# Three of twelve conditioning units per layer moved from TensorE matmuls to VectorE row dot products

## The diff under test

`ADA_AT` loses its last three places (units 18, 20 and 28), so nine conditioning units per layer stay on TensorE. The other three are six blocks of 128 rows of the transposed weights (`ada_rows`, transposed on the host as `ada_t` was before) times two conditioning vectors, twelve row dot products on VectorE: `row 0` to `row 11`. They stand in the list behind units 31, 33, 35, 37 (two each), 40 (three) and 41 (one). Their weights come in three 1 MB loads into `ada_raw`. Both vectors are loaded again in each layer, broadcast over the partitions, and `row s` on ScalarE applies Silu to them behind unit 29. The last row is followed by the addition of the bias.

```diff
--- before.py
+++ after.py
@@ -49,14 +49,16 @@
 
 ADA_COL = 256
 SUM_COL = 384
-ADA_AT = (0, 2, 4, 6, 8, 10, 12, 14, 16, 18, 20, 28)
+ADA_AT = (0, 2, 4, 6, 8, 10, 12, 14, 16)
 PACK = len(ADA_AT)
 MOD_UNITS = 24
+ROW_UNITS = MOD_UNITS // DEPTH - PACK
+ROWS_AT = {31: (0, 1), 33: (2, 3), 35: (4, 5), 37: (6, 7), 40: (8, 9, 10), 41: (11,)}
 LATE_AT = {("up0", 3 + n): 8 + n for n in range(8)}
 LATE_AT.update({("down0", n): 16 + n // 2 if n % 2 else n // 2 for n in range(8)})
 LATE_AT.update({("up0", 11 + n): 20 + n // 2 if n % 2 else 4 + n // 2 for n in range(8)})
 LATE = tuple(LATE_AT.values())
-assert sorted(LATE) == list(range(MOD_UNITS)) and DEPTH * PACK == MOD_UNITS
+assert sorted(LATE) == list(range(MOD_UNITS))
 S_AT = 2 * (PACK - 1)
 AHEAD = 2
 
@@ -239,6 +241,9 @@
         if n >= 5 and n % 2 == 1:
             if 4 <= k - 1 < len(BATCHES):
                 order.append(("o low", k - 1))
+        if n == 29:
+            order.append(("row s",))
+        order.extend(("row", p) for p in ROWS_AT.get(n, ()))
         if n == 1:
             order += [("spread",), ("small",), ("rope", "qi")]
         if n == 2:
@@ -573,10 +578,11 @@
         rowsum = sb("rowsum", [P, 2, 4])
         rowinv = sb("rowinv", [P, 4])
         top8 = sb("top8", [P, 8])
-        at[0] += 448
+        at[0] += 448 + 224
         s_f = sb("s_f", [P, 2, KC])
         token_r = sb("token_r", [P, 2, 4])
         fg_gain = sb("fg_gain", [P, KC])
+        row_sum = sb("row_sum", [P, 2, 2 * ROW_UNITS])
         kept = at[0]
         used1 = at[0]
         at[0] = base
@@ -644,6 +650,8 @@
         late_all = sb("late_all", [P, D], offset=area + 8192)
         late_sum = sb("late_sum", [P, 2, 48], offset=area + 12288)
         assert used2 <= kept - 128, (used2, kept)
+        s_rows = qk[1][:, :, :].rearrange("p c t -> p (c t)").rearrange("p (s k) -> p s k", s=2)
+        row_all = [v[1][:, :, :].rearrange("p t n -> p (t n)"), probs[1][:, :, :].rearrange("p c t -> p (c t)")]
         x_in = h[:, :, :].rearrange("p c t -> p (c t)").rearrange("p (t f) -> p t f", t=2)
         vec_in = qk[0][:, 0:2, :].rearrange("p a b -> p (a b)")[:, 0:VROWS].rearrange("p (a b) -> p a b", a=3)
         assert used1 <= SBUF_BYTES, used1
@@ -660,6 +668,7 @@
         pe_steps, act_steps, dve_steps, pool_steps = (sem(f"{n}_steps") for n in ("pe", "act", "dve", "pool"))
         raw_loaded = [sem(f"raw_loaded{s}") for s in range(SLOTS)]
         ada_loaded = sem("ada_loaded")
+        row_loaded, s_rows_loaded = sem("row_loaded"), sem("s_rows_loaded")
         late_loaded = (sem("late_loaded0"), sem("late_loaded1"))
         s_loaded = sem("s_loaded")
         vec_loaded = sem("vec_loaded")
@@ -798,9 +807,27 @@
                         sp.dma_start(dst[:, 0:KC // 2, :], src[:, 0:KC // 2, :]).then_inc(half_loaded, 16)
                         dst, src = dst[:, KC // 2:KC, :], src[:, KC // 2:KC, :]
                     sp.dma_start(dst, src).then_inc(raw_loaded[u % SLOTS], 16)
+                    for r, at_u in enumerate((24, 38, 42)):
+                        if u == at_u:
+                            if r:
+                                sp.wait_ge(dve_steps, dve_.at(f"row {4 * r - 1}"))
+                            else:
+                                sp.wait_ge(pe_steps, pe_.at(f"ada{PACK - 1}"))
+                            row0 = 256 * (ROW_UNITS * layer + r)
+                            sp.dma_start(ada_raw[:, :].rearrange("p (m k) -> p m k", m=2),
+                                         ins["ada_rows"][row0:row0 + 256, :].rearrange("(m p) k -> p m k", p=P)
+                                         ).then_inc(row_loaded, 16)
+                    if u == 31:
+
+                        sp.wait_ge(pe_steps, pe_.at("scores11"))
+                        c_row = ins["vectors"][ROWS["c"]:ROWS["c"] + 16, :].rearrange("(o a) p -> o (a p)", o=1)
+                        sp.dma_start(s_rows.rearrange("p s k -> p (s k)"), c_row.to_broadcast([P, 2 * D])
+                                     ).then_inc(s_rows_loaded, 16)
                     if u in (40, 41) and layer == DEPTH - 1:
 
                         t = u - 40
+                        if t == 1:
+                            sp.wait_ge(dve_steps, dve_.at("row 5"))
                         if t == 0:
                             sp.wait_ge(pe_steps, pe_.at("values15"))
                         sp.dma_start(c_in[:, t, :], ins["ctx"][0, t * P:t * P + P, :]).then_inc(ctx_loaded[t], 16)
@@ -821,8 +848,11 @@
                     for n, slot_n in enumerate(ADA_AT):
                         if u == (1 if (layer, n) == (0, 0) else min(slot_n + 2, len(UNITS) - 1)):
 
-                            if layer or n:
-                                sp.wait_ge(pe_steps, pe_.at(f"ada{(n - 1) % PACK}", before=n == 0))
+                            if n:
+                                sp.wait_ge(pe_steps, pe_.at(f"ada{n - 1}"))
+                                sp.sem_inc(sp_passed, 1)
+                            elif layer:
+                                sp.wait_ge(dve_steps, dve_.at(f"row {4 * ROW_UNITS - 1}", before=True))
                                 sp.sem_inc(sp_passed, 1)
                             sp.dma_start(ada_raw[:, :].rearrange("p (c n) -> p c n", c=KC),
                                          ada_columns(*divmod(layer * PACK + n, MOD_UNITS))).then_inc(ada_loaded, 16)
@@ -839,7 +869,7 @@
                     t = LATE_LOAD[u]
                     n = LATE.index(t)
                     if n == 0:
-                        sp.wait_ge(pe_steps, pe_.at(f"ada{PACK - 1}", before=True))
+                        sp.wait_ge(dve_steps, dve_.at(f"row {4 * ROW_UNITS - 1}", before=True))
                         sp.wait_ge(dve_steps, dve_.at(f"h2 lo011 {KC - 1}"))
                         c_row = ins["vectors"][ROWS["c"]:ROWS["c"] + 16, :].rearrange("(o a) p -> o (a p)", o=1)
                         sp.dma_start(s_row[:, :, :].rearrange("p s k -> p (s k)"), c_row.to_broadcast([P, 2 * D])
@@ -1682,6 +1712,8 @@
                             k = JOBS[(kind, i, j)]
                             gb = bank_g[k % BANKS][:, :].rearrange("p (m t) -> p m t", m=2)
                             if kind == "qi":
+                                if i == 0:
+                                    act.wait_ge(dve_steps, dve_.at(f"row {4 * ROW_UNITS - 1}", before=True))
                                 dst = qk[1][:, 2 * i:2 * i + 2, :]
                             elif kind[0] == "q" or kind[0] == "k":
 
@@ -1733,6 +1765,9 @@
                         k = JOBS[("ada", i, 0)]
                         nc.scalar.activation(dst, bank_g[k % BANKS][:, 0:256], ACT.Copy
                                              ).then_inc(act_steps, act_.step(f"empty{k}", f"ada row{i}"))
+                    elif what == "row s":
+                        act.wait_ge(s_rows_loaded, 16 * (layer + 1))
+                        nc.scalar.activation(s_rows, s_rows, ACT.Silu).then_inc(act_steps, act_.step("row s"))
                     elif what == "squares":
                         i, = arg
                         act.wait_ge(dve_steps, dve_.at(f"empty{JOBS[('out', i, 0)]}"))
@@ -2551,6 +2586,30 @@
                         nc.vector.tensor_tensor(o_lo[:, c:c + 2, t], o_gated[:, k % 2, :, :],
                                                 o_hi[:, c:c + 2, t].bitcast(F32), ALU.subtract
                                                 ).then_inc(dve_steps, dve_.step(f"o lo{k}"))
+                    elif what == "row":
+                        p_, = arg
+                        r, m, s_ = p_ // 4, p_ % 4 // 2, p_ % 2
+                        if p_ == 0:
+                            dve.wait_ge(act_steps, act_.at("row s"))
+                            dve.wait_ge(pe_steps, pe_.at("values11"))
+                        if p_ == 6:
+                            dve.wait_ge(pe_steps, pe_.at(f"turn15 {BATCHES[15][1]}"))
+                        if p_ % 4 == 0:
+                            dve.wait_ge(row_loaded, 16 * (ROW_UNITS * layer + r + 1))
+                        w = ada_raw[:, :].rearrange("p (m k) -> p m k", m=2)
+                        own()
+                        nc.vector.scalar_tensor_tensor(row_all[int(p_ >= 6)], w[:, m, :], 1.0, s_rows[:, s_, :], ALU.mult,
+                                                       ALU.mult, accum_out=row_sum[:, s_, 2 * r + m:2 * r + m + 1]
+                                                       ).then_inc(dve_steps, dve_.step(f"row {p_}"))
+                        if p_ == 4 * ROW_UNITS - 1:
+
+                            c0 = 2 * PACK * DEPTH + 2 * ROW_UNITS * layer
+                            bias_ = vec[:, ROWS["ada_b"] + c0:ROWS["ada_b"] + c0 + 2 * ROW_UNITS]
+                            own()
+                            nc.vector.tensor_tensor(
+                                mod[:, 0, c0:c0 + 2 * ROW_UNITS, :].rearrange("p c s -> p s c"), row_sum[:, :, :],
```

(3 more changed lines are left out.)

## The computation

```python
def second_block(x, c, ctx, c_ctx, norm1_g, norm2_g, ada_w, ada_b, ...):
    s_lat = jax.nn.silu(c)
    s_ctx = jax.nn.silu(c_ctx)
    for layer in range(DEPTH):
        ...
        mod = (s_lat @ ada_w[layer] + ada_b[layer])[:, None, :]
        mod_c = s_ctx @ ada_w[layer] + ada_b[layer]
        sh1, sc1, g1, sh2, sc2, g2 = jnp.split(mod, N_MOD, axis=-1)
        csh1, csc1, cg1, csh2, csc2, cg2 = jnp.split(mod_c, N_MOD, axis=-1)
        h = modulate(x, norm1_g[layer], sh1, sc1)
        h_c = modulate(ctx, norm1_g[layer], csh1, csc1)
        ...

def reference(x, norm_gain, ...):
    x = first_block(x, norm_gain, w_in, forget_bias, w_branch, w_out, final_gain)
    return second_block(x, c_2, ctx_2, c_ctx_2, ...)
```

## Baseline

| | before |
|---|---|
| time, median of 3 runs (lowest to highest) | 1559.91 us (1559.86 to 1560.09) |
| the profiled execution's own time | 1558.57 us |
| its span | 1556.8 us |
| TensorE matmuls, busy | 1529.9 us (98%) |
| VectorE, busy | 1035.4 us (67%) |
| ScalarE, busy | 758.2 us (49%) |
| GpSimd, busy | 100.6 us (6%) |
| mean granted TensorE clock | 0.997 |
| DMA, mean | 168 GB/s |

### Profiler output for the unedited kernel

How to read it: one execution, slowest core, us unless ns; L and a number is a source line. 1 busy time by engine, 2 the same in 40 slices (tenths; PEclk the granted TensorE clock), 3 DMA queues, 4 the chain that set the end, 5 groups by cost and what they waited for, 6 DMA issues and landing times.

```text
span 1556.8 us, 31388 instructions
## 1 busy us (share of the span) xinstructions
PE 1529.9 (98%) x13577; PEld 1464.8 (94%) x13577; DVE 1035.4 (67%) x1347; ACT 758.2 (49%) x1133; POOL 100.6 (6%) x79
## 2 busy tenths in 40 slices
PE   7999999999999999999999999999999999989999
PEld 7998999999999999999999999999999996889999
DVE  6777767578887775763567668876355348667675
ACT  5555555455455545653365322333255328655453
POOL 1311000003110000000020000000011003000000
PEclk9999999999999999999999999999999999999999
DMA  8776454576765545622045657663335224245864
GB/s 291 233 243 224 156 179 147 189 233 215 241 218 178 172 163 190 213 83 77 6 131 174 202 183 247 215 209 104 90 128 171 84 82 107 83 142 153 235 177 135
DMA packets 312637, 260.92 MB, mean 168 GB/s; under 512 B 24114, under 2 KB 298546, under 8 KB 312372
## 3 DMA queue, kind: packets, MB, share of 16 engines
q1 hardware_dynamic: 294884, 254.07, 50.4%
q10 hardware_dynamic: 17616, 4.85, 1.5%
HBM read 257.85 MB, written 1.05 MB: 166 GB/s over the span
## 4 chain that ended last, share of the span: by engine, by line
PE 57%; issue 7%; DVE 4%; ACT 2%; POOL 1%; DMA 0%; ACTq 0%; DVEq 0%; POOLq 0%
PE banks_g L1485 34%; PE banks_g L1011 8%; PE banks_g L1183 5%; DVE w_lo L2592 1%; ACT w_hi L1876 1%; PE banks_g L1347 1%; PE banks_g L1363 1%; PE banks_g L1000 1%; PE banks_g L1446 0%; PE bank_s L1519 0%; POOL bias L2204 0%; PE bank_t L1533 0%; PE bank_t L934 0%; PE bank_o L1158 0%; PE banks_g L991 0%
## 5 line engine op out<-in xcount | busy, mean ns | idle before, releaser
L1485 PE MATMUL banks_g<-h_hi,w_lo 128*128 128x256 f32 x1296 | 360.4, 278 | 1.5 <-DVE w_lo L2592 0.6
L1485 PE MATMUL banks_g<-h_lo,w_hi 128*128 128x256 f32 x1296 | 358.3, 277 | 0.0
L1485 PE MATMUL banks_g<-h_hi,w_hi 128*128 128x256 f32 x1296 | 358.3, 276 | 0.0
L2592 DVE TENSOR_TENSOR w_lo<-raw,w_hi 128x2048 fp32r<-128x2048 f32 (+1 forms) x100 | 208.0, 2083 | 97.7 <-ACT w_hi L1876 97.5
L2280 DVE TENSOR_TENSOR w_lo<-raw,w_hi 128x2048 fp32r<-128x2048 f32 x92 | 211.7, 2303 | 67.3 <-ACT w_hi L1662 66.7
L1485 PEld LDWEIGHTS banks_g<-h_hi,w_lo 128*128 128x128 f32 x1296 | 243.5, 188 | 3.7 <-issue 0.9
L1485 PEld LDWEIGHTS banks_g<-h_lo,w_hi 128*128 128x128 f32 x1296 | 243.4, 188 | 0.1
L1485 PEld LDWEIGHTS banks_g<-h_hi,w_hi 128*128 128x128 f32 x1296 | 243.4, 188 | 0.0
L1011 PE MATMUL banks_g<-h_hi,w_lo 128*128 128x256 f32 x800 | 225.9, 282 | 0.0
L1011 PE MATMUL banks_g<-h_lo,w_hi 128*128 128x256 f32 x800 | 221.4, 277 | 0.0
L1011 PE MATMUL banks_g<-h_hi,w_hi 128*128 128x256 f32 x800 | 221.4, 277 | 0.0
(11 more groups left out here) (433 smaller groups left out, 3256.4 us busy)
## 6 DMA issues: line engine op xcount, KB each, us to landing
raw<-w_in SPq DMA_DIRECT2D x75, 1024.0 KB, 4.8
raw<-w_up SPq DMA_DIRECT2D x88, 512.0 KB, 5.0
ada_raw<-ada_w SPq DMA_DIRECT2D x24, 1024.0 KB, 7.2
raw<-w_down SPq DMA_DIRECT2D x32, 704.0 KB, 4.5
raw<-w_branch SPq DMA_DIRECT2D x12, 1024.0 KB, 4.9
ada_raw<-ada_t SPq DMA_DIRECT2D x12, 1024.0 KB, 5.0
late_raw<-ada_t SPq DMA_DIRECT2D x12, 1024.0 KB, 5.0
raw<-qkv SPq DMA_DIRECT2D x12, 1024.0 KB, 5.0
```

The source lines that it names most:

```text
L1485: last = nc.tensor.matmul(to, w[:, c, m0:m0 + P], a[:, c, s_ * SEQ:s_ * SEQ + SEQ], start=(m, s_, c, n) == (0, 0, 0, 0), stop=(m, s_, c, n ...
L2592: nc.vector.tensor_tensor(w_lo[:, u % SLOTS, 0:n], raw[:, u % SLOTS, 0:n], w_hi[:, u % SLOTS, 0:n].bitcast(F32), ALU.subtract).then_inc(dv ...
```

## Timing with the edit

The kernel now needs 0.63% more time.

The changed kernel took 1570.97 us (median of four executions, 1567.80 to 1573.12) against 1560.00 us of the kernel before (with one execution more than the three of the table before): ratio 1.0063, 95% interval 1.0050 to 1.0076, 10 to 11 us slower. It is slower in both; how much of the first figure belongs to the change is part of the question.

A forecast was written before the change was run, and what follows sets the result against it. TensorE was taken as the bound where the change acts. Units removed -4.2, waits for the pairs +6.6 and Silu +1.0 gave +3.4 us, less some overlap about +3: 1562.9 us, range 1558.5 to 1566.0.

The forecast's parts named there:

- The direction and the mechanism: Rows behind units 31 and 33 delay VectorE's masking of batches 14 and 15, TensorE waits; about +3 us, slower chance 0.46.
- waits for the pairs: TensorE waits about 1.0 us at batch 14 and 2.3 us more at batch 15: 3.3 per layer, 6.6 in all.
- overlap: Some overlap of the added waits was taken off the sum of +3.4 us, leaving about +3 us.
- The saving: Six removed conditioning units on TensorE, at most 6.2 us; the one behind unit 18 dropped in both layers, about 4.2 left.
- the Silu term: Silu on ScalarE, 1.9 us plus function table changes ahead of batch 13's chain: estimated 0.5 us of wait per layer.

## Afterwards

### Why the prediction was right on the mechanism and too low on its price

**The direction and the mechanism were right.** The prediction said that the early pairs of row products, behind units 31 and 33, would make VectorE late for the masking of attention batches 14 and 15, and TensorE would wait for their probabilities. That is the main cause of the measured slowdown: with the same work but the rows moved behind the last masking, the kernel took 1559.0 us, as before or slightly less (ratio 0.9992, 0.9983 to 1.0001), while unmoved it took 1571.0 in one measurement and 1566.4 in a second (ratios 1.0063 and 1.0038). Each of the two layers has a stage with these batches, from the transpose of batch 7 to the turn of the conditioning sums behind unit 37. It took 123.9 us before, 127.3 in both layers of the changed kernel's first trace, and 122.4 with the rows moved.

**What was too low was the price.** The forecast was about +3 us in all, that is 1562.9 us, and 1566.0 at most. By its own terms (units removed, waits for the pairs, Silu) the sum was +1.7 us for each of these stages, before something was taken off for overlap; they measured +3.4 in three of four and +4.8 in the fourth.

**The saving was right.** It was put at 4.2 us instead of the full 6.2, because one removed unit per layer stands ahead of batch 7, where TensorE waits for VectorE anyway. With the three units left out and nothing in their place the kernel took 1555.9 us (ratio 0.9970, 0.9960 to 0.9981), each stage was 2.1 us shorter, and the wait at batch 7 grew from 0.81 to 1.76 us: that microsecond only changed its name.

**The waits for the pairs were right.** Forecast: about 1.0 us at batch 14 and 2.3 more at batch 15. With Silu left out, so that only the pairs acted, they were 0.86 us and 3.16 instead of 0.68, that is 2.5 more.

**The first step that failed: the Silu term was mis-sized.** It was an estimate of 0.5 us of wait per layer; the wait that Silu added was 1.8. In the changed kernel Silu of 1.9 us stands between two table loads. ScalarE's timeline in layer 1:

```profile
548.54 1.28 ACT L1770 ACT_TABLE_LOAD   x1
549.83 1.92 ACT L1770 ACTIVATE qk<-qk 128x2048 f32<-128x2048 f32 x1
551.66 0.57 ACT L1698 ACTIVATE probs_t<-bank_t 128x512 f32<-128x512 f32 x1
552.13 1.90 ACT L1692 ACTIVATE w_hi<-raw 128x2048 fp32r<-128x2048 f32 x1
553.94 0.58 ACT L1742 ACTIVATE scaled<-banks_g 128x512 f32<-128x512 f32 x1
554.54 1.28 ACT L1881 ACT_TABLE_LOAD   x1
```

VectorE waits for that `w_hi` (3.84 us of idle before its `w_lo` at 554.07; 1.53 us without Silu) and carries the delay past batch 13, which had room for it, to batch 14: there the wait rose from 0.86 to 2.69 us. Of those 1.8 us per layer, 0.4 to 1.8 end up in the time, by whether batch 15's wait shrinks in exchange: the stage took 126.9 us without Silu and 127.3 or 128.7 with it. The Trainium skill, page "ScalarE: Activation LUTs", section "What ACT_TABLE_LOAD costs", puts a load at about 1283 ns and a drain of some 1380 ns beside it. The load agrees with 1.28 us here; of a drain nothing is seen, Silu starts 1.29 us after the load's start. Here the measurement decides.

**The second step that failed: the sum had no term for the clock.** The prediction added waits as if TensorE went on at full speed behind them, and took something off for overlap. In each layer of each kernel with an early pair, the granted clock fell once to 1.2 GHz behind one of the long waits (2.7 to 3.3 us): a mean of 0.79 over 8 us, or 0.83 over 10, or 0.86 over 12, 1.7 us of full-speed work lost each time. It shows best with Silu left out (1565.3 us for the whole kernel): the forecast's other terms give +1.2 us for the stage, by their measured sizes too, and it took +3.0. With one pair early, behind unit 33, it was 3.8 us longer than with all rows late, of which the wait gives 2.4 (3.25 against 0.84).

**How the two add up.** For a stage of the changed kernel, from the traces: three units less, -3.1; batch 7, +0.96; batch 14, +2.69 (0.86 the pair's, 1.8 Silu's); batch 15, +2.5 where TensorE reached it at full speed. That is +3.0 without any fall of the clock, 1.3 above the forecast's 1.7, all of it Silu's. Where the clock fell behind the last wait, its 1.7 come on top: +4.7, measured +4.8. Where it fell behind batch 14's wait, TensorE came slower to batch 15 and waited only 1.6 us there instead of 3.2: +0.93 in place of +2.5, so +3.2 with the clock, measured +3.4. There most of the clock's price is paid by a shorter wait, and the excess over the forecast is mainly Silu's; this was so in three of the four places.

The Trainium skill, page "TensorE: Matmul & The Clock Gate", section "What's actually happening", says that half rate is the default and activity releases it. The traces agree in three of these four places, with 1.00 before the 2.69 us wait and a fall behind it; in the fourth, a wait of 2.68 us was followed by 1.00, and the fall came behind the next one.

**The rest isn't explained.** Of the first profiled execution's 12.3 us, 6.8 stand in the stages with the rows. 2.0 stood ahead of batch 7 in layer 0, and 3.8 behind the second layer's turn of the conditioning sums, 3.6 of it one stretch of 90 us with matmuls every 0.118 us instead of 0.113. In the second profile of the same kernel these were 0.8 and 0.6. That speaks for the execution and against the change, but it isn't shown: only one execution of each measurement was profiled, the kernel before has a single profile, and behind that second turn the other six profiles of the changed kernel and its variants are longer than it too, by 0.6 to 2.2 us. The two intervals of the ratio (1.0050 to 1.0076, 1.0023 to 1.0053) barely touch; why the second measurement came out lower (median 1566.4 us, its profiled execution 1568.0) stays open, and so does what starts the slower matmuls.

### What to carry to other kernels

A microsecond of work moved from the busiest engine to one that is 67% busy is free only where that engine's next product isn't already waited for: look for the consumers of it whose rows have no idle in front, and put the work behind the last of them. A wait of two to three microseconds on TensorE should be priced with the clock that may fall behind it, here up to 1.7 us more. A delay on a third engine counts too, where the late engine has no idle left to absorb it: here Silu on ScalarE added 1.8 us to a wait of 0.9. And work that saves time ahead of an existing wait saves nothing until the wait's own chain gets shorter.

### What was unexpected of the hardware

- The clock's fall behind a given wait wasn't certain. Behind the 2.7 us wait at batch 14 it came in three of the four places profiled, and in the fourth it came one wait later. Near the start, it fell behind a wait of 1.38 us in one execution of the changed kernel (mean 0.72 over 6 us), while the waits of about 1.77 us at batch 7, two in each of seven profiles, were followed by none. The kernel before has falls as well, one between 12 and 18 us (mean 0.72) behind a wait of 2.2 us, and one between 1364 and 1376 us (mean 0.72).
- A fall at the first of two waits is cheaper than at the second: TensorE, slowed, reaches the second later and waits less there (1.6 instead of 3.2 us). The same stage of the same kernel's second layer took 127.3 us with the first and 128.7 us with the second.
- Matmuls of one shape had two start-to-start times at full granted clock, 0.113 and 0.118 us, in stretches of 5 to 100 us.
